# Router logits from unscaled turned rows, one token tile after the other, and three more weight chunks loaded ahead

### What does this kernel compute?

```python
def moe(u, w_router, b_router, w_gu, b_gu, w_dn, b_dn):   # u = rmsnorm(h, g_moe), 256 x 1024
    logits = jnp.dot(xt, w_router) + b_router              # 32 experts
    top_logit, top_e = lax.top_k(logits, 4)
    gate = jax.nn.softmax(top_logit, axis=-1)
    ...                                                    # tokens grouped by expert
    def expert_block(args):
        e, xs = args
        hh = jnp.dot(xs, w_gu[e]) + b_gu[e]                # w_gu[e] 1024 x 2048
        glu, lin = jnp.split(hh, 2, axis=-1)
        glu = jnp.minimum(glu, 7.0)
        lin = jnp.clip(lin, -7.0, 7.0)
        act = glu * jax.nn.sigmoid(1.702 * glu) * (lin + 1.0)
        return jnp.dot(act, w_dn[e]) + b_dn[e]             # w_dn[e] 1024 x 1024
    ...                                                    # weighed by gate, summed per token
# h = h + mixed @ w_o;  h = h + moe(rmsnorm(h, g_moe), ...)
```

### Which lines change?

The router's weight is multiplied by g_moe once, and h is turned unscaled, one token tile after the other, into four banks. The logits come out with tokens on the partitions, by matmuls with the turned rows stationary; a second product that summed four partial results (`stk`) is gone. Top four and mask are made per tile. Positions count from one, so the subtraction of one is gone, and the tests on overflow move by one. The gates are computed after the selection (`gates_in`), the bias matmuls of expert 0 before the positions. GpSimd's constants no longer wait for h, and a load of p is issued later. Three more places (12, 13, 14) lie in the arena, where later tiles of the experts are; each is filled once, with chunk 6 of expert 1 and chunks 6 and 7 of expert 0.

```diff
-        uTp = ar(8192, KD, T)
+        uTp = ar(8192, 4, 512)
...
+        places += [ar(4096, 2048), ar(6144, 2048), ar(8192, 2048)]
...
         take_turns([0, 1, 2, 3, 8, 9, 10, 4, 5, 6, 7])
-        load_gu(0)
+        for k in range(6):
+            load_gu(0, k)
+        load_gu(1, 0)
+        load_gu(1, 1, place=11)
+        load_gu(0, 6, place=13)
+        for k in range(2, 6):
+            load_gu(1, k)
+        load_gu(1, 6, place=12)
+        load_gu(0, 7, place=14)
+        load_gu(1, 7)
...
# SyncE, which issues the loads
+                elif i == 12:
+                    e.wait_ge(s_blo, 2)
+                elif i == 13:
+                    e.wait_ge(*BK.filled(U_mo[1]))
+                elif i == 14:
+                    e.wait_ge(*BK.filled(U_l[1]))
...
# GpSimd
-            e.wait_ge(*h_o(1, 1))
             e.memset(tri, 1.0).then_inc(pool.sem, 1)
...
-            e.wait_ge(s_gate, 1)
-            e.dma_start(prow2, I["p"][0, 0].rearrange("(t p) d -> p t d", p=P)).then_inc(s_p, 16)
             e.wait_ge(*pool["eoh", 1])
+            e.wait_ge(*BK.filled(U_o[1][1]))
...
# ScalarE
-            root("moe", 0, 0, 2)
...
+            e.wait_ge(*h_o(0, 1))
+            e.activation(u[:, 0, :], h[:, 0, :], ACT.Square, accum_out=ss[:, 0:1]).then_inc(squares.sem, 1)
+            root("moe", 0, 0, 1)
+            e.wait_ge(*BK.filled(U_uT[0][0]))
+            e.activation(uTp[:, 0, :], whole(U_uT[0][0]), ACT.Copy).then_inc(taken[U_uT[0][0][0]], 1)
+            e.wait_ge(*h_o(1, 1))
+            e.activation(u[:, 1, :], h[:, 1, :], ACT.Square, accum_out=ss[:, 1:2]).then_inc(squares.sem, 1)
+            e.wait_ge(*BK.filled(U_uT[1][0]))
+            e.activation(uTp[:, 2, :], whole(U_uT[1][0]), ACT.Copy).then_inc(taken[U_uT[1][0][0]], 1)
+            root("moe", 1, 1, 1)
             prime(ACT.Exp)
-            e.wait_ge(*BK.filled(U_r))
-            e.activation(lgq, whole(U_r, T), ACT.Copy).then_inc(taken[U_r[0]], 1)
...
# VectorE
+            e.tensor_tensor(wr[:, :, :], wr[:, :, :], bc(cols[:, g0:g0 + KD].unsqueeze(2), [P, KD, NE]), ALU.mult).then_inc(s_wg, 1)
...
+            add_o(0, 0)
+            add_o(0, 1)
+            add_o(1, 0)
+            mean(0, D, squares["moe", 0], "moe")
+            add_o(1, 1)
+            over_root("moe", 0, 0, 1)
+            turned_out(0)
+            turned_out(1)
+            rows_out(0)
             mean(1, D, squares["moe", 1], "moe")
...
+                step(e.tensor_copy(f8[:, t, :], i8[:, t, :]))
+                e.wait_ge(*own.now())
+                step(e.tensor_tensor(oh[:, t], bc(i32.unsqueeze(1), [P, 4, NE]), bc(f8[:, t, 0:4].unsqueeze(2), [P, 4, NE]),
+                                     ALU.is_equal))
+                e.wait_ge(*own.now())
+                e.tensor_reduce(mk[:, t, :], oh[:, t].rearrange("p j e -> p e j"), AX.X, ALU.add).then_inc(s_mk, 1)
+            rows_out(1).then_inc(normed.sem, 1)
...
-            step(e.tensor_scalar(posm, posm, -1.0, None, ALU.add))
...
             select(0)
             rows_of(0)
+            gates_in()
             select(1)
             gathered(0)
             gates(0)
...
# TensorE
+            for t in range(2):
+                for half in range(2):
+                    x = U_uT[t][half]
+                    claim(x)
+                    e.wait_ge(*h_o(t, half))
+                    for q in range(4):
+                        k = 4 * half + q
+                        y = e.transpose(ps[:, x[0], q * P:(q + 1) * P], h[:, t, k * P:(k + 1) * P], ident[:, :])
+                    y.then_inc(full[x[0]], 1)
+            e.wait_ge(s_wg, 1)
+            for t in range(2):
+                claim(U_l[t])
                 for k in range(KD):
...
-                y = e.matmul(ps[q, U_r[0], 0:T], wr[:, k, :], uTp[:, k, :], start=k < 4, stop=k >= 4)
...
-                e.matmul(whole(U_l[t], NE), lgq[:, t * P:(t + 1) * P], stk, start=True,
-                         stop=True).then_inc(full[U_l[t][0]], 1)
+                    if k % 4 == 0:
+                        e.wait_ge(*BK.emptied(U_uT[t][k // 4]))
+                    y = e.matmul(whole(U_l[t], NE), uTp[:, 2 * t + k // 4, (k % 4) * P:(k % 4 + 1) * P], wr[:, k, :],
+                                 start=k == 0, stop=k == KD - 1)
+                y.then_inc(full[U_l[t][0]], 1)
+            e.wait_ge(s_blo, 2)
+            bias(0)
             claim(U_pos)
...
-            e.wait_ge(s_blo, 2)
-            bias(0)
             gather_two(0)
             up(0)
```

More of the change, by code:

```diff
@@ L206, in build_program @@
         i32, tri, mk, oh = ar(10368, NE), ar(10400, P), ar(10528, 2, NE), ar(10592, 2, 4, NE)
-        gT, gs, bdn, stk = ar(10848, T), ar(11104, NE), ar(11136, D), ar(12160, NE)
-        lgq = gT
+        gT, gs, bdn = ar(10848, T), ar(11104, NE), ar(11136, D)
         Sg = msk[:, 0:2, :].rearrange("p t (e c s) -> p t e c s", e=2, c=2)
@@ L307, in build_program, with load_gu @@
         L_gu, L_dn = {}, {}
-        def load_gu(x):
-            L_gu[x] = [load(I["w_gu"][0, x, k * P:(k + 1) * P, :], 2048, place=11 if (x, k) == (1, 3) else None)
-                       for k in range(KD)]
+        def load_gu(x, k, place=None):
+            L_gu.setdefault(x, {})[k] = load(I["w_gu"][0, x, k * P:(k + 1) * P, :], 2048, place=place)
         def load_dn(x):
@@ L316, in build_program @@
         take_turns([0, 1, 2, 3, 8, 9, 10, 4, 5, 6, 7])
-        load_gu(0)
+        for k in range(6):
[8 more added lines that the diff above has]
+        load_gu(1, 7)
         for x in range(1, NE):
-            load_gu(x)
+            for k in range(KD if x > 1 else 0):
+                load_gu(x, k)
             load_dn(x - 1)
@@ L352, in build_program @@
         act_own, dve_own = sem("s_act_own"), sem("s_dve_own")
-        pool = Events(sem("s_pool"), zero=1, ident=1, mzero=2, msk=3, iota=1, one=1, tri=2, i32=1, stk=5, ez=1, eoh=2, wz=1)
+        pool = Events(sem("s_pool"), zero=1, ident=1, mzero=2, msk=3, iota=1, one=1, tri=2, i32=1, ez=1, eoh=2, wz=1)
         squares = Events(sem("s_squares"), attn=2, c=4, sb=2, mla=2, moe=2, ple=2, fin=4, mix=4, ffn=2, end=4)
-        means = Events(sem("s_means"), attn=1, c=1, sb=1, mla=1, moe=1, ple=1, fin=2, mix=2, ffn=2, end=2)
-        roots = Events(sem("s_roots"), attn=1, c=1, sb=1, mla=1, moe=1, ple=1, fin=2, mix=2, ffn=2, end=2)
+        means = Events(sem("s_means"), attn=1, c=1, sb=1, mla=1, moe=2, ple=1, fin=2, mix=2, ffn=2, end=2)
+        roots = Events(sem("s_roots"), attn=1, c=1, sb=1, mla=1, moe=2, ple=1, fin=2, mix=2, ffn=2, end=2)
         normed = Events(sem("s_normed"), attn=1, c=1, sb=1, mla=1, moe=1, gates=1, fin=1, ffn=1)
@@ L371, in build_program @@
         s_topd, s_tope = sem("s_top_shifted"), sem("s_top_exps")
-        s_gate, s_mk, s_sel = sem("s_gate"), sem("s_mask"), sem("s_sel")
+        s_mk, s_sel, s_wg = sem("s_mask"), sem("s_sel"), sem("s_router_weights")
         s_uT = [sem("s_uT_dve"), sem("s_uT_act")]
@@ L414, in build_program @@
         U_mT = takes(2)
-        U_uT = takes(4)
-        U_r, U_l = take(), takes(2)
+        U_uT = [takes(2) for _ in range(2)]
+        U_l = takes(2)
         U_pos = take()
@@ L551, in _ @@
                     e.wait_ge(s_over, 1)
-                    most = e.value_load(over, min_val=0, max_val=T - 1)
-                    with e.If(most >= CAP):
+                    most = e.value_load(over, min_val=0, max_val=T)
+                    with e.If(most >= CAP + 1):
                         e.wait_ge(*BK.filled(U_dn[OVX - 1]))
@@ L591, in _ @@
                                 channel_multiplier=1).then_inc(pool.sem, 1)
-            e.iota(iota, [[1, CAP]], base=0, channel_multiplier=0,
+            e.iota(iota, [[1, CAP]], base=1, channel_multiplier=0,
                    allow_small_or_imprecise_dtypes=True).then_inc(pool.sem, 1)
@@ L625, in _ @@
                    allow_small_or_imprecise_dtypes=True).then_inc(pool.sem, 1)
[L626 to L630, removed]
             e.memset(Eoh, 0.0).then_inc(pool.sem, 1)
@@ L647, in _ @@
                               bc(Eoh[:, :, x:x + 1], [P, 2, CAP])).then_inc(s_Ex, 1)
+                if x == 2:
+                    e.dma_start(prow2, I["p"][0, 0].rearrange("(t p) d -> p t d", p=P)).then_inc(s_p, 16)
             e.wait_ge(*BK.filled(U_dn[NE - 1]))
@@ L819, in _ @@
             e.activation(bgu2, braw, ACT.Copy).then_inc(s_bhi, 1)
-            for t in range(2):
-                e.wait_ge(*h_o(t, 1))
-                e.activation(u[:, t, :], h[:, t, :], ACT.Square, accum_out=ss[:, t:t + 1]).then_inc(squares.sem, 1)
-            root("moe", 0, 0, 2)
[L826 to L831, removed]
+            e.wait_ge(*h_o(0, 1))
[8 more added lines that the diff above has]
+            root("moe", 1, 1, 1)
             prime(ACT.Exp)
-            e.wait_ge(*BK.filled(U_r))
-            e.activation(lgq, whole(U_r, T), ACT.Copy).then_inc(taken[U_r[0]], 1)
             e.wait_ge(s_topd, 1)
@@ L1339, in _, with add_o @@
-            e.wait_ge(s_brt, 16)
```

(73 more changed lines are left out.)

### What did one profiled run look like?

How to read it: one execution, slowest core, us unless ns; L and a number is a source line. 1 busy time by engine, 2 the same in 40 slices (tenths; PEclk the granted TensorE clock), 3 DMA queues, 4 the chain that set the end, 5 groups by cost and what they waited for, 6 DMA issues and landing times.

```text
span 1463.8 us, 16751 instructions
## 1 busy us (share of the span) xinstructions
PE 1315.1 (90%) x6977; PEld 742.7 (51%) x6977; DVE 475.7 (33%) x753; ACT 392.5 (27%) x624; POOL 60.2 (4%) x118
## 2 busy tenths in 40 slices
PE   6979799999999988988889888898887999899998
PEld 6868534433433333332333333333232798799986
DVE  3576511111101111020110111111111778677765
ACT  4556301200110010010100101001001767655553
POOL 4000100000000000000000000000000411000000
PEclk9979899999999999999999999999999999899999
DMA  9424299999999999999999999999999984355530
GB/s 320 172 94 162 94 407 417 415 418 418 418 415 416 417 418 418 416 416 417 417 418 416 416 418 418 417 416 417 418 418 401 301 227 144 115 186 190 174 115 29
DMA packets 121884, 480.82 MB, mean 328 GB/s; under 512 B 8464, under 2 KB 43435, under 8 KB 89040
## 3 DMA queue, kind: packets, MB, share of 16 engines
q1 hardware_dynamic: 119344, 474.78, 82.1%
q0 software_dynamic: 2464, 4.95, 1.5%
HBM read 478.38 MB, written 1.31 MB: 328 GB/s over the span
## 4 chain that ended last, share of the span: by engine, by line
PE 55%; DMA 32%; DVE 6%; ACT 5%; issue 2%; SPq 0%; DVEq 0%; ACTq 0%
DMA ring<-in_w_dn_dram 28%; PE ps L1780 21%; PE ps L2121 13%; PE ps L2160 7%; DMA arena<-in_w_dn_dram 4%; PE ps L2085 4%; PE ps L2176 2%; DVE W L1110 2%; ACT arena L845 1%; PE ps L2093 1%; PE ps L2132 1%; ACT W L696 1%; PE ps L2146 1%; PE ps L2074 1%; PE ps L2140 1%
## 5 line engine op out<-in xcount | busy, mean ns | idle before, releaser
L2121 PE MATMUL ps<-ring,arena 128*64 128x512 f32 x1472 | 330.8, 599 | 6.3 <-DMA ring<-in_w_gu_dram 6.3
L2160 PE MATMUL ps<-ring,arena 128*64 128x512 f32 x760 | 179.1, 601 | 36.7 <-DMA ring<-in_w_dn_dram 36.3
L2121 PEld LDWEIGHTS ps<-ring,arena 128*64 128x64 f32 x1472 | 102.3, 138 | 216.0 <-issue 191.1
L1780 PE MATMUL ps<-W,X 128*128 128x512 f32 (+2 forms) x780 | 180.0, 393 | 21.1 <-DVE W L1110 14.5
L1780 PE MATMUL ps<-X,W 128*128 128x256 f32 x1560 | 188.7, 284 | 0.9 <-DVE W L1110 0.9
L1780 PEld LDWEIGHTS ps<-X,W 128*128 128x128 f32 x1560 | 187.7, 192 | 1.8 <-DVE W L1110 1.3
L1389 DVE TENSOR_SCALAR arena<-ps 128x512 f32<-128x512 f32 x32 | 22.1, 692 | 487.9 <-PE ps L2121 487.9
L1110 DVE TENSOR_TENSOR W<-ring,W 128x2048 fp32r<-128x2048 f32 (+3 forms) x66 | 149.0, 2258 | 90.2 <-ACT W L696 90.2
L1780 PEld LDWEIGHTS ps<-W,X 128*128 128x128 f32 x780 | 149.2, 198 | 50.0 <-DVE W L1110 16.5
L696 ACT ACTIVATE W<-ring 128x2048 fp32r<-128x2048 f32 (+3 forms) x67 | 126.0, 1881 | 97.8 <-PE ps L1780 94.4
L858 ACT ACTIVATE arena<-arena 128x512 f32<-128x512 f32 x32 | 20.2, 630 | 470.0 <-DVE arena L1389 470.0
(11 more groups left out here) (341 smaller groups left out, 960.8 us busy)
## 6 DMA issues: line engine op xcount, KB each, us to landing
ring<-in_w_gu_dram SPq DMA_DIRECT2D x184, 1024.0 KB, 19.5
ring<-in_w_dn_dram SPq DMA_DIRECT2D x95, 1024.0 KB, 22.7
arena<-in_w_gu_dram SPq DMA_DIRECT2D x72, 1024.0 KB, 20.2
arena<-in_w_dn_dram SPq DMA_DIRECT2D x33, 1024.0 KB, 21.5
ring<-in_w_up_dram SPq DMA_DIRECT2D x22, 1024.0 KB, 5.0
ring<-in_w_in_dram SPq DMA_DIRECT2D x16, 1024.0 KB, 13.2
ring<-in_w_down_dram SPq DMA_DIRECT2D x11, 1024.0 KB, 4.9
ring<-in_w_o_dram SPq DMA_DIRECT2D x4, 1024.0 KB, 4.8
```

The source lines that it names most:

```text
L1780: y = e.matmul(o, l, r, start=start and i == 0, stop=stop and i == 2)
L2121: y = e.matmul(ps[c * 64:c * 64 + 64, use[0], :], xs[:, k, c0:c0 + CAP], w[:, half * D + c * 512:half * D + (c + 1) * 512], start=False, s ...
L2160: y = e.matmul(ps[c * 64:c * 64 + 64, DB, :], a, w[:, kk % 2, c * 512:(c + 1) * 512], start=kk == 0, stop=kk == KD - 1)
```

### How fast was the old version?

| what | value |
|---|---|
| median of 3 runs | 1464.38 us |
| profiled execution, its time and its span | 1465.48 us, 1463.8 us |
| mean granted TensorE clock | 0.981 |
| TensorE busy (matmuls) | 1315.1 us, 90% |
| VectorE, ScalarE, GpSimd busy | 475.7, 392.5, 60.2 us |
| HBM read | 478.38 MB, 328 GB/s over the span |
| w_dn matmuls (L2160, ring), idle before them for transfers | 36.3 us |
| share of the chain that ended last: TensorE, transfers | 55%, 32% |

### Faster or slower?

The edit hardly moved the run time (-0.39%).

The changed kernel takes 1459.06 us (median of 7 runs, 1458.45 to 1461.12), the kernel before 1464.88 us beside it. The ratio is 0.9961, 95% interval 0.9950 to 0.9973: 5.7 us less, 4.0 to 7.3. In a later comparison on one chip it was 0.9966 (0.9954 to 0.9977). The profiled execution took 1459.06 us, its span is 1457.0 us.

The account below looks back on a forecast made before the run. The experts' weight stream at 418 GB/s sets that stage's end, and the router delays its start. 1464.4 us less 5.2 for the router and 2 for the early chunks gives 1457.2 us, range 1452.5 to 1461.5.

Parts of the forecast that it names:

- the larger term: Router before the experts: a shorter path to the gather saves 5.2 us (3 at the low clock, 7.3 with a faster gather).
- The router's path: Router after the last addition to h: logits end near 165.5, selection starts at 168.5, gather at 169.2, 5.2 us earlier.
- the term of the chunks: Experts' weight stream: three chunks loaded ahead are 7.5 us on paper, of which about 2 us are kept.
- The mechanism behind that term: Expert 2's gap: the stream, about nine chunks ahead, fills the ring of eleven and pauses; the restart costs about 2.5 us.
- The warning: Logits at low clock; stream dry three times, 2.5 us each, as one-use buffers release nothing: about 1467 us; slower 0.02.

### Why the prediction came near, and which step missed

The main cause of the gain is the router. With the new router alone and the old loads the kernel took 1460.73 us in both comparisons (ratios 0.9969 and 0.9970), 4.4 to 4.5 us less than before (2.6 to 6.3 by the intervals); with both parts 1459.06 and 1459.67 us, 5.0 to 5.7 us less. In the traces the stage from the last addition to h to expert 0's first product takes 15.3 us instead of 19.95 with the new router alone, and 2.9 and 3.5 us of these 4.7 are still there when the last expert's weights land. What is counted to the router holds a later load of p, and its share was not separated (on the old router, with that load moved and three chunks loaded ahead, the stage was 0.65 us shorter). The prediction was 1457.2 us, 5.2 us from the router and 2 us from the chunks: the direction and the larger term held, the total was about 2 us too low. That it came so near is partly luck: what the early chunks brought fits a faster gather, which the sum had not counted, and not a lead of the stream.

- **The router's path was read right.** It was said that dropping the second product of the logits, the wait for both tiles and the gate arithmetic would bring the selection to 8.1 us and the gather to 8.8 us behind the last addition to h; they came at 7.8 and 8.6 us, so the gather starts 5.4 us sooner. The logits with 128-column stationary operands, put at 3.8 us for 32 passes, took 3.66 us at the granted clock of 1.0 (2.4 GHz). The sum left the gather at its 6.0 us. Expert 0 started 4.7 us sooner with the router alone and 6.2 us with the chunks; the 1.5 us between them are the gather, 6.74 us against 5.23 us, in which the clock came back from 0.5 to 1.0 sooner.

- **The step that missed is the term of the chunks:** three chunks loaded ahead, 7.5 us on paper, were to pay "about 2" after one restart of 2.5 us. (That difference is 5; how it became 2 was not worked out.) On the new router the kernels with and without the chunks differ by 1.06 us on one chip, not clear of zero, and by the trace the stream is 0.36 chunk behind at 170 us into the experts, where it should have been 0.8 ahead. From expert 0's first product to the last landing of w_dn it takes 948.9 and 949.2 us with the chunks, 949.4 and 948.9 without: nothing of their lead is left there, and what remains for the 1 us is the gather's 1.5 us. On the old router the same three chunks did pay: 2.6 us (1.2 to 4.1), with the move of p's load in it.

- **The mechanism behind that term was right, but it acts at three places and not at one.** The prediction let the stream fill the ring of eleven buffers once, in expert 2's gap, and pay one restart. In the trace the lead of 3 chunks over the router alone shrinks in three places, counted from expert 0's first product: to 1.7 by 30 us (the one-use places of experts 0 and 1 release nothing to load into; 21.9 of the 22 chunks that had a place are in), to 1.06 by 55 us (expert 2's gap as predicted, 30.9 of 31), and to -0.41 by 90 us, behind the gap before expert 3. The last costs most: with the router alone 41.5 of 43 chunks are in when the first place comes free there, so a lead of more than 1.5 could not pass, whatever was loaded ahead. In the changed kernel the ring was full (43.0 of 43), and the pause and restart cost 0.94 chunk.

- **The warning was partly borne out.** The prediction's strongest way to a loss had the stream run dry three times because one-use buffers release nothing, and the logits at the low clock. There are three dips (238, 295 and 213 GB/s in windows of 5 us, against 405 to 410 with the router alone), but they cost the chunks' gain and not the router's; the low clock did not come in the logits.

- **What a full ring adds:** once the stream waits for TensorE, anything that slows TensorE in the gap slows the stream. With the new router and the chunks the granted clock falls to 0.5 (1.2 GHz) in the gap before expert 3, which becomes 2.6 us longer (expert 3's products start 79.8 us behind expert 0's instead of 77.2). With the chunks on the old router it stayed at 1.0 there, and that kernel was 0.95 chunk, 2.4 us, further at 170 us; its last weights landed 946.5 us behind expert 0's first product instead of 948.9. By this comparison the change got 1.5 us in the gather and lost more in the gap; no run changed the clock alone.

- **That room, and not the number of early chunks, is what limits the stream was shown by adding room.** With two more places that stay in the ring (thirteen instead of eleven), the new router took 1455.07 us without the three early chunks and 1455.77 us with them: by the ratios 4.5 and 4 us better than with eleven places. The two are 0.7 us apart with overlapping intervals, so the early chunks pay nothing clear here either. In the traces the stretch from expert 0's first product to the last landing is 943.9 and 944.4 us, 5 us less than with eleven. Without the early chunks the wider ring was not full in the gap before expert 3 (43.5 of 45), and its two chunks more came through; with them it was (45.1 of 45, as 43.0 of 43 with eleven). The forecast of 8 us for the run with all of them was wrong because it let the three early chunks pay in a wider ring; that ring is also filled further at the start (17 chunks), so it is just as full in the gap.

A lone chunk lands in 5.0 us here and a chunk in a full queue takes 2.51 us at 418 GB/s; the difference, 2.5 us, is near the 2.4 us that the restart cost. The Trainium skill, "SBUF — State Buffer", section "The DMA setup-cost knee", states a fixed cost of about 2 us per transfer and fits 2 us plus the bytes at 436 GB/s; an estimate from that is 4.4 us for a lone chunk, 0.6 us below the measured 5.0, and the measurement decides.

### What carries over to other kernels?

A stream through a ring of buffers can only carry a lead as large as the ring is at its fullest moment; count, at the longest pause of the consumer, the chunks that are in against the places that exist there. If the ring is nearly full at that moment, chunks loaded ahead into buffers that serve once are taken back, and only places that stay (or a shorter pause, or an earlier first release) move the end. What starts the consumer earlier, as the shorter router did, is kept for the larger part (2.9 and 3.5 of 4.7 us at the end of the experts here).

### What did the runs show of the hardware that was not expected?

TensorE's granted clock followed one of two patterns, and each came again. In three profiles with the new router and the one-use chunks, the clock returned to 1.0 within the gather (5.23, 5.25 and 5.34 us) and fell to 0.5 in the gap before expert 3 (in the changed kernel its eight scatter products took 2.01 us, 1.12 before). In three with the new router and without the chunks, the gather took 6.74, 6.66 and 6.13 us and the clock stayed at 1.0 in that gap. TensorE's work up to the gather is the same in all of them. What chooses the pattern was not tried. The Trainium skill, "TensorE: Matmul & The Clock Gate", section "What's actually happening", says that the clock is set by how busy the array has been recently, and that the point of change varies from run to run of one kernel; here it came out alike in two profiles of one kernel (6.74 and 6.66 us, 5.23 and 5.34 us).
